# Query banks, load order and value products rescheduled in a three-layer attention kernel

## What was changed

In the latent layer both query halves now go to `FB[1]`, and the waits on the two banks follow: the second query half waits for the copies and the square of the first, the next pair's first key half only for the square of the rotary query. ScalarE makes the second half of the rotary swap after the first query square. For the first pair, VectorE turns the keys before the weight splits of tile 15 and no longer after that tile's eviction, and the loads of two later units stand a tile earlier in SyncE's list. In NSA the last head makes its value products at the same places as the others.

```diff
-                if n and n % NI in ((0, 5, 9) if n < NALL - NI else (0, 4, 8)):
+                if n and n % NI in (0, 5, 9):
                     values(n // 4 - 1)
...
-                if t == 15:
+                if t == 14:
                     st.load(sp, QRU[0] + 4)
                     st.load(sp, QNU[0] + 4)
...
             def key(i, e):
                 if i:
-                    N.wait(pe, i - 1, f"dve.cq{1 - e}", f"act.sq{1 - e}")
+                    if e:
+                        N.wait(pe, i - 1, "dve.cq1", "act.sq1")
+                    else:
+                        N.wait(pe, i - 1, "act.sqr")
...
             def query(i, e):
                 if e:
-                    N.wait(pe, i, "dve.qg", "act.sqr")
+                    N.wait(pe, i, "dve.cq0", "act.sq0")
                 else:
                     N.wait(pe, i, "dve.kr1")
-                N.did(st.features(pe, QNU[i], FB[1 - e][:, :], e * P, CH_, CL, 0), "pe", f"qn{e}")
+                N.did(st.features(pe, QNU[i], FB[1][:, :], e * P, CH_, CL, 0), "pe", f"qn{e}")
...
             def value(i, j):
                 if i + 1 < NP:
                     N.wait(pe, i + 1, f"dve.ck{j}")
                 else:
-                    N.wait(pe, i, f"dve.cq{1 - j}", f"act.sq{1 - j}")
+                    if j:
+                        N.wait(pe, i, "dve.cq1", "act.sq1")
+                    else:
+                        N.wait(pe, i, "act.sqr")
...
             def query_square(i, e):
                 N.wait(act, i, f"dve.cq{e}", f"pe.rk{e}")
-                N.did(A(SQ[:, e, :], FB[1 - e][:, :], ACT.Square), "act", f"sq{e}")
+                N.did(A(SQ[:, e, :], FB[1][:, :], ACT.Square), "act", f"sq{e}")
...
                 swapped(QRF, 0)
+
+            def rotary_swap_end(i):
                 W.did(swapped(QRF, 1), "act", "sw")
...
                 if more:
                     rotary_swap(q)
                     query_square(q, 0)
+                    rotary_swap_end(q)
...
-                do(f"cqh{e}", V.tensor_copy(QNH[e], FB[1 - e][:, :]))
+                do(f"cqh{e}", V.tensor_copy(QNH[e], FB[1][:, :]))
                 N.wait(dve, i, f"dve.cqh{e}")
-                do(f"cq{e}", TTn(QNL[e], FB[1 - e][:, :], f32(QNH[e]), ALU.subtract))
+                do(f"cq{e}", TTn(QNL[e], FB[1][:, :], f32(QNH[e]), ALU.subtract))
...
-                     15: [lambda: keys(0), lambda: st.split_low(dve, QRU[0] + 3), lambda: rotary_gain(0), lambda: query_copy(0, 0), lambda: st.split_low(dve, QNU[0] + 3)],
+                     15: [lambda: st.split_low(dve, QRU[0] + 3), lambda: rotary_gain(0), lambda: query_copy(0, 0), lambda: st.split_low(dve, QNU[0] + 3)],
...
             for t in range(2, AT):
+                if t == 15:
+                    keys(0)
                 for h in halves:
                     st.split_low(dve, AU[t, h] + 3)
```

More of the change, by code:

```diff
@@ L2940, in _ @@
                      13: [lambda: key_square(0, 0), lambda: key_square(0, 1), lambda: st.split_high(act, KU[0] + 3)], 14: [lambda: root(0, "k")],
-                     15: [lambda: st.split_high(act, QRU[0] + 3), lambda: key_high(0, 0), lambda: key_high(0, 1), lambda: rotary_key_high(0), lambda: rotary_square(0), lambda: rotary_swap(0), lambda: query_square(0, 0), lambda: st.split_high(act, QNU[0] + 3)],
+                     15: [lambda: st.split_high(act, QRU[0] + 3), lambda: key_high(0, 0), lambda: key_high(0, 1), lambda: rotary_key_high(0), lambda: rotary_square(0), lambda: rotary_swap(0), lambda: query_square(0, 0), lambda: rotary_swap_end(0), lambda: st.split_high(act, QNU[0] + 3)],
                      16: [lambda: rotary_high(0), lambda: query_square(0, 1)], 17: [lambda: root(0, "q")]}
```

## The computation

```python
def mla_layer(x, pos, norm_g, w_in, q_norm_g, w_q_up, kv_norm_g, w_kv_up, q_gain, k_gain, w_out):
    b, s, _ = x.shape
    z = rms_norm_2(x, norm_g) @ w_in
    cq, ckv, k_pe, gate = jnp.split(
        z, [A_Q_LORA, A_Q_LORA + A_KV_LORA, A_Q_LORA + A_KV_LORA + A_ROPE], axis=-1)
    q = (rms_norm_2(cq, q_norm_g) @ w_q_up).reshape(b, s, A_HEADS, A_QK)
    kv = (rms_norm_2(ckv, kv_norm_g) @ w_kv_up).reshape(b, s, A_HEADS, A_NOPE + A_V)
    k_nope, v = kv[..., :A_NOPE], kv[..., A_NOPE:]
    ...
    q = rms_norm_2(q, q_gain)
    k = rms_norm_2(k, k_gain)
    q = jnp.concatenate([q[..., :A_NOPE], rope(q[..., A_NOPE:], pos)], axis=-1)
    k = jnp.concatenate([k[..., :A_NOPE], rope(k[..., A_NOPE:], pos)], axis=-1)
    o = mla_attend(q, k, v, pos).reshape(b, s, A_WIDTH)
    return x + (o * jax.nn.silu(gate)) @ w_out
```

## Where the time went without the edit

| what | value |
|---|---|
| time of the profiled execution | 3192.65 us |
| its span in the trace | 3190.9 us |
| TensorE (PE) busy | 3149.4 us, 99% |
| VectorE (DVE) busy | 1769.9 us, 55% |
| ScalarE (ACT) busy | 1254.5 us, 39% |
| DMA, mean over the span | 102 GB/s |
| high part of a 128x1024 unit, ScalarE L517, mean | 1042 ns |
| low part of a 128x1024 unit, VectorE L523, mean | 1230 ns |
| load of a 512 KB unit of `a_w_in`, issue to landing, median | 4.4 us |

### Its profile

How to read it: one execution, slowest core, us unless ns; L and a number is a source line. 1 busy time by engine, 2 the same in 40 slices (tenths; PEclk the granted TensorE clock), 3 DMA queues, 4 the chain that set the end, 5 groups by cost and what they waited for, 6 DMA issues and landing times. The chain is left out here.

```text
span 3190.9 us, 51639 instructions
## 1 busy us (share of the span) xinstructions
PE 3149.4 (99%) x21539; PEld 2574.1 (81%) x21539; DVE 1769.9 (55%) x3074; ACT 1254.5 (39%) x1992; POOL 185.2 (6%) x148
## 2 busy tenths in 40 slices
PE   8999999999999999999999999999999999999999
PEld 6877777777778778678888888888888888888787
DVE  5235555565666653644457776335556655665822
ACT  4124343433444422423346665323344434443421
POOL 0000000001010101000001010110000000000000
PEclk9999999999999999999999999999999999999999
DMA  8423333333232443333331213433223323332452
GB/s 246 116 76 93 91 93 96 97 90 88 61 97 69 148 139 97 108 103 100 106 103 53 56 55 119 149 112 113 86 81 99 93 73 99 93 93 79 159 158 80
DMA packets 492526, 324.25 MB, mean 102 GB/s; under 512 B 27130, under 2 KB 448605, under 8 KB 491782
## 3 DMA queue, kind: packets, MB, share of 16 engines
q1 hardware_dynamic: 492294, 320.94, 34.7%
HBM read 276.05 MB, written 44.85 MB: 101 GB/s over the span
## 5 line engine op out<-in xcount | busy, mean ns | idle before, releaser
L535 PE MATMUL PS<-XH,WHT 128*128 128x512 f32 (+1 forms) x2224 | 899.6, 404 | 2.8 <-DVE AR L1032 1.1
L523 DVE TENSOR_TENSOR WLT<-AR,WHT 128x1024 fp32r<-128x1024 f32 (+1 forms) x430 | 526.4, 1230 | 656.8 <-ACT WHT L517 656.3
L537 PE MATMUL PS<-XH,WLT 128*128 128x512 f32 (+1 forms) x2224 | 872.5, 392 | 0.0
L517 ACT ACTIVATE WHT<-AR 128x1024 fp32r<-128x1024 f32 (+1 forms) x430 | 446.9, 1042 | 632.1 <-PE PS L537 472.7
L536 PE MATMUL PS<-XL,WHT 128*128 128x512 f32 (+1 forms) x1712 | 670.9, 392 | 0.0
L535 PEld LDWEIGHTS PS<-XH,WHT 128*128 128x128 f32 (+1 forms) x2224 | 416.8, 187 | 105.9 <-issue 11.3
L537 PEld LDWEIGHTS PS<-XH,WLT 128*128 128x128 f32 (+1 forms) x2224 | 417.1, 188 | 97.3
L536 PE MATMUL PS<-ARR,WHT 128*128 128x512 f32 x1024 | 404.4, 395 | 0.0
L536 PEld LDWEIGHTS PS<-XL,WHT 128*128 128x128 f32 (+1 forms) x1712 | 321.0, 188 | 71.8 <-issue 4.6
L536 PEld LDWEIGHTS PS<-ARR,WHT 128*128 128x128 f32 x1024 | 192.4, 188 | 39.9 <-issue 0.2
L535 PE MATMUL PS<-XL,WHT 128*128 128x512 f32 x512 | 203.5, 398 | 0.1
(11 more groups left out here) (492 smaller groups left out, 5137.9 us busy)
## 6 DMA issues: line engine op xcount, KB each, us to landing
AR<-b_w_in SPq DMA_DIRECT2D x128, 512.0 KB, 4.0
AR<-w_in SPq DMA_DIRECT2D x122, 512.0 KB, 4.1
AR<-a_w_in SPq DMA_DIRECT2D x48, 512.0 KB, 4.4
AR<-w_out SPq DMA_DIRECT2D x32, 512.0 KB, 4.3
AR<-a_w_out SPq DMA_DIRECT2D x32, 512.0 KB, 4.1
AR<-b_w_out SPq DMA_DIRECT2D x32, 512.0 KB, 4.1
proj_scratch<-AR SPq DMA_DIRECT2D x33, 256.0 KB, 2.2
AR<-a_w_kv_up SPq DMA_DIRECT2D x32, 256.0 KB, 3.7
```

The lines of the kernel that those rows point to most:

```text
L517: self.nc.scalar.activation(self.shaped(self.high, n), self.shaped(self.raw, n), ACT.Copy).then_inc(self.s_high, 1)
L523: self.nc.vector.tensor_tensor(self.shaped(self.low, n), self.shaped(self.raw, n), f32(self.shaped(self.high, n)), ALU.subtract).then_inc( ...
L535: mm(out, wh, xh[k0 + c], start=(start and c == 0), stop=False)
L537: last = mm(out, wl, xh[k0 + c], start=False, stop=(stop and c == nk - 1))
```

## A guess before measuring

The prediction took TensorE, working almost without a break in the pair stage, to bound the kernel. Its terms, 4.3 + 5.2 - 0.7 = 8.8 us, gave 3201.4 us, range 3197 to 3205.5 us.

## On the chip

| | before | changed |
|---|---|---|
| median time, us | 3191.15 | 3207.98 |
| lowest to highest | 3187.68 to 3193.34 | 3205.68 to 3211.15 |
| span of the profiled execution | 3190.9 | 3209.6 |
| TensorE busy | 3149.4 (99%) | 3154.8 (98%) |

A forecast was written before the change was run, and what follows sets the result against it.

The forecast's parts named there:

- the loop's pairs: Latent layer: each of seven pairs after the first loses about 0.62 us as the second query product awaits ScalarE's square: 4.3 us.
- the gain: Keys' earlier start in the latent layer and the last NSA head's later value products may give back about 0.7 us.
- The wait ahead of tile 16: Latent layer: tile 16's weights, loaded behind two moved loads, are ready near 1535.5, TensorE there about 1530.2: 5.2 us in the sum.

## Afterwards

### Why the prediction was wrong

It forecast a slower kernel, by 8.8 us, from two costs and a small gain: 4.3 us in the loop's pairs, 5.2 us at tile 16 and 0.7 us given back. The kernel became slower by 17 us (3191.15 to 3207.98), beyond the range of 3197 to 3205.5. In the traces the three terms are 4.8 us, 9.0 us and, in place of the gain, a loss of 4.3 us.

**The loop's pairs were right.** The step was that the second query half, now in the first half's bank, waits until ScalarE's square has read it, 0.62 us in each of seven pairs, 4.3 us. In the trace of the kernel before, from the product's start to the end of the square (1761.56 to 1762.13), it is 0.57 us, and in the changed trace the product starts another 0.10 us after the square ends; each pair takes about 0.69 us more (45.65 against 44.96 us), 4.8 us. The bank change alone, on the kernel before, took 3194.47 us against 3189.06.

**The wait ahead of tile 16 was right, its price too small, and this term of the sum failed too.** The step was that tile 16's loads stand behind one that waits for a low part made only after the keys, and that TensorE then waits about 5 us. It waited 6.16 us, since the loads needed 5.8 us from issue to the split (1533.22 to 1539.06), with another load ahead of them, where 4.4 us and "some more" was reckoned. What the sum left out is what follows such a wait: the granted clock fell to 0.50, and tile 16's products ran at 0.43 us instead of 0.23 until about 1547 us, which cost another 2.8 us. With 24 redundant products put into the wait and nothing else changed, the clock stayed at 1.00 and these 2.8 us went. All in all this place cost 9.0 us and not 5.2. With the two loads put back it cost nothing and the kernel took 3198.69 us, against 3189.87 before; with the keys put back instead, 3.9 us stayed and the kernel took 3203.36 us. So the order of the loads is the cause, and the keys' new place, harmless alone, enlarges it.

**The step that failed in its direction is the gain.** The keys' earlier start and the last NSA head's later value products were to give back 0.7 us; no row of the kernel before was put under this term. With the loads put back the keys gained about 0.1 us, and with the loads moved they made the loss at tile 16 larger (9.0 instead of 3.9 us). The value products cost 4.3 us, because of the wait that they had filled. At their old place they ran while VectorE scaled the next probabilities. At the new place TensorE first waited for these, 2.07 and 1.84 us, and behind the first wait the clock fell to half. With the old places alone put back, the stretch from the transposition ahead of these products to the first product behind the head took 32.4 us again instead of 36.65, and the kernel 3202.24 us.

So the main cause of the measured loss is three places where TensorE, which the kernel before keeps busy 99% of the time, now waits: 9.0 us at tile 16, 4.8 us in the pairs' queries and 4.3 us in the last NSA head, together 18.1 of the 18.7 us between the two profiled executions. Of these, about 4.5 us (2.8 at tile 16 and 1.7 in the head) are clock that the waits cost behind them. The remaining 0.6 us is within what unchanged stretches differ between the two traces (-0.4 us in the first 643 us, +1.1 us in the 818 us between the head and the latent layer's first keys).

### What to carry to other kernels

Where one engine is busy 99% of the time, ask of every moved piece of its work which wait it was filling, and not only what it waits for itself. In an in-order queue of loads, look at what each load waits for before it is moved ahead of others: the ones behind it inherit that wait. Price a wait on TensorE as the wait and the slower products behind it, which here added nearly half of it again at tile 16 (2.8 us to 6.16).

### What was not expected of the hardware

Behind a wait of only 2.07 us TensorE's granted clock fell: in the changed kernel it was 0.59 in the window 646 to 648 us, while behind a wait of 1.84 us at 663 us the value products took their usual 2.32 us. It is not the same in each execution: behind the same 2.07 us wait, the run with redundant products at tile 16, whose head is that of the changed kernel, kept 1.00 in this window, while the run with only the two loads put back and the one with only the keys put back stood at 0.50. The fall can also come after the work has begun again: with the keys put back, the products behind a wait of 3.44 us ahead of tile 15's rotary query started at 1531.31 us at the full rate, ran at 0.43 us spacing from 1532.87 to 1535.85 us, and were back at the full rate after that.
